# A hybrid attention step in which the sample's window attention runs inside the prompt's last three tiles, and the first output projection between the last tile's units

**Profiler page.** One profiled execution on the slowest core, in us unless ns is written; L12 is line 12 of the kernel. 1 busy time (PEld: TensorE's weight loads), 2 busy tenths in 40 slices (PEclk: granted clock), 3 DMA queues, 4 the chain that ended last, 5 costly groups with the idle time before them and its releaser, 6 DMA issues. The chain is left out here.

```text
span 2389.0 us, 27673 instructions
## 1 busy us (share of the span) xinstructions
PE 2104.7 (88%) x9960; PEld 1049.5 (44%) x9960; DVE 838.7 (35%) x2196; ACT 623.3 (26%) x1395; POOL 222.1 (9%) x330
## 2 busy tenths in 40 slices
PE   7999979989788787879998999998998888888786
PEld 3555545563233333345544556554555333333233
DVE  2554555541210111123425766643553221011114
ACT  2444431111110111123325555521111111011114
POOL 0010101101111111100000000010001111111103
PEclk9999989989998999989999999998998999899899
DMA  6000027358999999975551010355528999999997
GB/s 235 19 10 19 5 81 270 114 226 351 419 418 419 420 418 415 404 279 170 135 90 23 14 27 14 106 183 184 223 99 317 419 419 418 419 417 416 417 393 303
DMA packets 177036, 580.97 MB, mean 243 GB/s; under 512 B 80098, under 2 KB 84802, under 8 KB 125970
## 3 DMA queue, kind: packets, MB, share of 16 engines
q1 hardware_dynamic: 91410, 501.76, 53.1%
q10 hardware_dynamic: 64160, 35.42, 5.0%
q0 software_dynamic: 21328, 41.99, 4.7%
HBM read 541.39 MB, written 73.37 MB: 257 GB/s over the span
## 5 line engine op out<-in xcount | busy, mean ns | idle before, releaser
L1600 PE MATMUL m_ps_gu<-ring,m_xT 128*64 128x512 f32 x2080 | 511.7, 649 | 103.0 <-issue 99.7
L1600 PEld LDWEIGHTS m_ps_gu<-ring,m_xT 128*64 128x64 f32 x2080 | 174.9, 149 | 434.2 <-issue 429.9
L1609 PE MATMUL m_ps_y<-ring,m_hT 128*64 128x512 f32 x1040 | 249.0, 623 | 68.3 <-DVE m_hT L1451 67.7
L1445 DVE TENSOR_TENSOR m_h<-m_act,m_ps_gu 128x256 f32<-128x256 f32 x64 | 27.0, 422 | 596.2 <-ACT m_act L1182 596.2
L1499 PE MATMUL m_ps_y<-w_o,oT_all 128*128 128x512 f32 x512 | 233.3, 605 | 3.3 <-PEq L179 3.3
L591 PE MATMUL a_ps_q<-a_w,a_hT 128*128 128x512 f32 x384 | 189.2, 608 | 3.8 <-DMA a_w<-swa_w_qkv 3.8
L1182 ACT ACTIVATE m_act<-m_ps_gu 128x256 f32<-128x256 f32 x64 | 24.5, 383 | 561.3 <-PE m_ps_gu L1600 561.3
L1609 PEld LDWEIGHTS m_ps_y<-ring,m_hT 128*64 128x64 f32 x1040 | 71.6, 142 | 200.7 <-issue 120.1
L2363 PE MATMUL h_ps_s<-h_kT,h_qT 96*128 96x512 f32 (+3 forms) x384 | 152.4, 507 | 7.0 <-ACT h_p L2216 3.9
L1099 POOL DMA_INDIRECT expert_rows<-m_y,m_rows_i x64 | 64.5, 1007 | 871.8 <-DVE m_y L1455 844.0
L1499 PEld LDWEIGHTS m_ps_y<-w_o,oT_all 128*128 128x128 f32 x512 | 95.8, 194 | 108.1 <-issue 108.1
(11 more groups left out here) (417 smaller groups left out, 2583.1 us busy)
## 6 DMA issues: line engine op xcount, KB each, us to landing
ring<-moe_w_down SPq DMA_DIRECT2D x130, 1024.0 KB, 23.3
ring<-moe_w_gate SPq DMA_DIRECT2D x124, 1024.0 KB, 21.3
ring<-moe_w_up SPq DMA_DIRECT2D x124, 1024.0 KB, 24.0
ring<-expert_rows SPq DMA_DIRECT2D x16, 1024.0 KB, 9.3
x_ffn<-misc ACTq DMA_DIRECT2D x18, 512.0 KB, 5.0
normed<-m_y ACTq DMA_DIRECT2D x18, 512.0 KB, 6.4
places<-mla_pages SPq DMA_DIRECT2D x28, 272.0 KB, 3.7
a_w<-swa_w_qkv SPq DMA_DIRECT2D x12, 512.0 KB, 11.3
```

Of the source, the lines that this page charges most:

```text
L1600: ins = eng.matmul(gu_now[r], xT_now[:, i, r], w[:, slot, s, 0:2, DE * i:DE * i + DE], start=i == 0, stop=i == KC - 1)
L1609: ins = eng.matmul(ps_y[r, n, :], hT[:, i, r], w[:, slot, s, 2, D * i + 512 * n:D * i + 512 * n + 512], start=i == 0, stop=i == 1)
```

**Old kernel.**

- time, median of 3 runs: 2384.77 us (2383.7 to 2387.47)
- profiled execution: time, span: 2391.07 us, 2389.0 us
- TensorE busy: 2104.7 us (88%)
- VectorE, ScalarE, GpSimd busy: 838.7, 623.3, 222.1 us
- mean DMA rate: 243 GB/s

**Reference program.**

```python
hp, hs = rms_norm(xp, norm_attn[0]), rms_norm(xs, norm_attn[0])
q, k, v = split(hp @ w_qkv + b_qkv)              # 16 query heads, 4 key heads of 64
sc = q @ kk.T / 8 + bias                          # prompt: blocks of 128, this block and the one before
m = maximum(max(sc), sinks); p = exp(sc - m)
o = (p / (sum(p) + exp(sinks - m))) @ vv
ap = o @ w_o + b_o
# sample: the same with kk = [buf_k (128 rows), k (4 rows)], vv likewise; gives a_s, and kk[4:], vv[4:] as outputs
xp, xs = xp + ap, xs + a_s
f = hier_moe(rms_norm(concat(xp, xs), norm_ffn[0]), ...)   # 64 experts, top 2
...
```

**Change tried.** The sample's rows are normalised, projected (with tile 5 of 0 to 7), scored (tile 6) and finished (tile 7) inside the prompt's tiles; all of their turnings, scores and values pass through ps_t as further rounds. The stage swa_sample_attention and its barrier are gone. w_o and the PSUM tile of the output projection are reserved before the attention, and the transfers of w_o and of the caches' copies are issued from the attention's own queue; the first prompt tile's output projection (16 products) is made between the units of the last, by the table FILL. In the last tile the scores are made two units ahead. The tail starts with the addition to that finished product. The diff, cut:

```diff
-        ps_q = c.ps("ps_q", [P, 2, 512])
+        ps_q = space["ps_y"]
...
+            HS_AT = PT - 4
+            FILL = ((0, 0), (0, 0), (0, 1), (1, 1), (1, 1), (1, 1), (1, 1), (2, 1))
...
-            for t in range(PT):
+            for t in range(PT - 1):
                 m = PAIRS * t
                 order += ([("r1", t - 1)] if t else []) + [("p", m), ("p", m + 1), ("q1", t), ("p", m + 2), ("p", m + 3)]
-                order += [("r0", t), ("p", m + 4), ("p", m + 5)] + ([("k", t + 1), ("q0", t + 1)] if t + 1 < PT else []) + [("p", m + 6)]
-                order += ([("h0", t + 2)] if t + 2 <= PT else []) + [("p", m + 7)] + ([("h1", t + 2)] if t + 2 <= PT else [])
-            order += [("r1", PT - 1)]
+                if t == HS_AT:
+                    order += [("hs", 0)]
+                if t == PT - 2:
+                    order.insert(len(order) - 2, ("ss", 0))
+                    order += [("ss", 1)]
+                order += [("r0", t), ("p", m + 4), ("p", m + 5)] + [("k", t + 1)] + ([("sq", 0)] if t == PT - 3 else []) + [("q0", t + 1), ("p", m + 6)]
+                order += ([("h0", t + 2)] if t + 2 < PT else []) + [("p", m + 7)] + ([("h1", t + 2)] if t + 2 < PT else [("ss", 2)])
+            order += [("r1", PT - 2), ("q1", PT - 1), ("p", LAST), ("sp", 0), ("p", LAST + 1), ("sp", 1), ("p", LAST + 2), ("pn", 0), ("p", LAST + 3)]
+            order += [("sv", 0), ("p", LAST + 4), ("r0", PT - 1), ("p", LAST + 5), ("p", LAST + 6), ("so", 0), ("p", LAST + 7), ("r1", PT - 1)]
...
+                eng.wait_ge(smp_done, 4)
+                eng.wait_ge(vn_clear, 1)
+                for b in range(NB):
+                    rows = slice(NT * b, NT * b + NT)
+                    eng.dma_start(vn[rows, b, :], vS[rows, :]).then_inc(vn_in, 16)
+                for n in range(2):
+                    for k in range(0, KC, 2):
+                        cols = slice(512 * n, 512 * n + 512)
+                        eng.dma_start(w_o[:, k:k + 2, cols], io["swa_w_o"][0].rearrange("(c p) n -> p c n", p=P)[:, k:k + 2, cols]).then_inc(wo_in[n], 16)
...
+                for name, src, _ in made:
+                    eng.dma_start(dst[name][:, 0:WIN - NT, :], io[src][0].rearrange("b w g d -> b w (g d)")[:, NT:, :]).then_inc(space["caches_out"], 16)
...
+                exps(LAST)
+                turned("r1", PT - 2)
+                turned("q1", PT - 1)
+                for i in range(PAIRS):
+                    if i + 1 < PAIRS:
+                        exps(LAST + i + 1)
+                    if i == 3 or i == 6:
+                        exp_sinks(PT - 1, i // 4)
+                    pT_out(LAST + i)
+                    if i < 2:
+                        probs_sample(i)
+                    if i == 2:
+                        eng.wait_ge(t_made, rounds["pn", 0] + 1)
+                        eng.copy(pnT, ps_t[0:NS, 0:P]).then_inc(t_done, 1)
+                    if i == 4:
+                        turned("r0", PT - 1)
+                    if i == 6:
+                        sample_rows(eng, eng.copy, 1)
...
+                def maxima_sample(n):
+                    nb = min(3, NB - 3 * n)
+                    at = slice(3 * n, 3 * n + nb)
+                    eng.wait_ge(t_made, rounds["ss", n] + 1)
+                    eng.tensor_tensor(ssum[:, at, :], ps_t[:, 0:nb * NK].rearrange("p (b k) -> p b k", b=nb),
+                                      sbias[:].unsqueeze(1).to_broadcast([P, nb, NK]), ALU.add).then_inc(t_done, 1)
+                    eng.wait_ge(t_done, rounds["ss", n] + 1)
+                    ch.link(eng.tensor_reduce(snm[:, at], ssum[:, at, :], AX.X, ALU.max, negate=True))
+                    ch.link(eng.tensor_scalar(ses[:, at], snm[:, at], sinkr[:], 0.0, ALU.add, ALU.min))
+                    ch.link(eng.tensor_scalar(snm[:, at], ses[:, at], sinkr[:], None, ALU.subtract))
+                    eng.sem_inc(s_max, 1)
...
                 def project_sample(k):
                     if k == 0:
-                        eng.wait_ge(t_done, rounds["h1", PT] + 1)
-                        eng.wait_ge(q_done, 2 * PT)
+                        eng.wait_ge(t_done, rounds["hs", 0] + 1)
+                        eng.wait_ge(q_done, 2 * (PT - 2) - 1)
                     for n in range(3):
-                        ins = eng.matmul(ps_q[NS * n:NS * n + NS, PT % 2, :], hT[:, PT % 2, k, 0:NS], w[:, k, 512 * n:512 * n + 512],
+                        ins = eng.matmul(ps_q[NS * n:NS * n + NS, 3 * (PT - 2) % 2, :], hS[:, k, :], w[:, k, 512 * n:512 * n + 512],
                                          start=k == 0, stop=k == KC - 1)
                     if k == KC - 1:
                         ins.then_inc(qkv_made, 1)
...
+                def scores_sample(n):
+                    if n == 0:
+                        eng.wait_ge(cache_in, 80)
+                        eng.wait_ge(spread, 2 * KVH)
+                    eng.wait_ge(t_done, rounds["ss", n])
+                    for b in range(3 * n, min(3 * n + 3, NB)):
+                        a = (b % 3) * NK
+                        for g in range(KVH):
+                            r = slice(HD * (g % 2), HD * (g % 2) + HD)
+                            ins = eng.matmul(ps_t[32 * g:32 * g + 32, a:a + NK], qs[r, b, g // 2, :], kc[r, b, g // 2, :],
+                                             start=True, stop=True)
+                    ins.then_inc(t_made, 1)
...
+                def values_sample():
+                    eng.wait_ge(vn_in, 16 * NB)
+                    eng.wait_ge(t_done, rounds["sv", 0])
+                    for g in range(KVH):
+                        eng.matmul(ps_t[32 * g:32 * g + 32, :].rearrange("p (b d) -> p b d", b=NB), pnT[:, 32 * g:32 * g + 32],
+                                   vn[:, :, HD * g:HD * g + HD], start=True, stop=False)
+                    for b in range(NB):
+                        for g in range(KVH):
+                            ins = eng.matmul(ps_t[32 * g:32 * g + 32, HD * b:HD * b + HD], spT[:, b, 32 * g:32 * g + 32],
+                                             vc[:, b, HD * g:HD * g + HD], start=False, stop=b == NB - 1)
+                    ins.then_inc(t_made, 1)
...
+                        if g == 1 and t == PT - 2:
+                            scores_sample(0)
...
+                scores(LAST)
+                scores(LAST + 1)
+                values(LAST // 2 - 1)
+                r_turn(PT - 2, 1)
+                q_turn(PT - 1, 1)
+                out = 0
+
+                def first_rows(n):
+
+                    nonlocal out
+                    for _ in range(n):
+                        half, k = out // KC, out % KC
+                        if k == 0:
+                            eng.wait_ge(wo_in[half], 16 * KC // 2)
+                            eng.wait_ge(q_done, 2 * PT)
+                        eng.matmul(ps_q[:, half, :], oT_all[:, place_of(0), k, :], w_o[:, k, 512 * half:512 * half + 512],
+                                   start=k == 0, stop=k == KC - 1)
+                        out += 1
+
+                for i in range(PAIRS):
+                    if i + 2 < PAIRS:
+                        scores(LAST + i + 2)
+                    if i == PAIRS - 1:
+                        eng.wait_ge(copied, 4)
+                    turn(LAST + i)
+                    first_rows(FILL[i][0])
+                    if i < 2:
+                        p_turn_sample(i)
+                    if i == 2:
+                        pn_turn()
+                        values(LAST // 2)
+                    if i == 3:
+                        values_sample()
+                    if i == 4:
+                        values(LAST // 2 + 1)
+                        r_turn(PT - 1, 0)
+                    if i == 6:
+                        values(LAST // 2 + 2)
+                        o_turn_sample()
+                    first_rows(FILL[i][1])
                 values(NU // 2 - 1)
                 r_turn(PT - 1, 1)
+                first_rows(2 * KC - out)
-        reserve_projection(nc, outer, space, 0)
-        swa_sample_attention(nc, io, dram, cst, oT_all, space["w_o"], space["caches_out"], stack, q, klast, v, sink, (kc, vc, sbias, owner, cache_in), ps_t, ps_q[:, 0], ps_q[:, 1].rearrange("p (a j) -> p a j", a=4), ps_o,
-                             [ps_s[:, n // 2, n % 2, :] for n in range(4)])
...
                 elif i == 0:
-                    project(i, 0)
-                    project(i, 1)
+                    if layer:
+                        project(i, 0)
+                        project(i, 1)
+                    else:
+                        eng.sem_inc(yo_made, 1)
+                        eng.sem_inc(yo_made, 1)
...
+                    reserve_projection(nc, outer, space, layer)
+                    space["ps_y"] = outer.enter_context(nc.psum_tensor("ps_y0", [P, 2, 512], F32))
```

More of the change, by code:

```diff
@@ L222, in swa_attention_phase @@
             c = Phase(nc, inner, "a_")
-            w = c.sb("w", [P, KC, QKV])
+            w_o = space["w_o"]
```

(157 more changed lines are left out.)

256 lines of the change are left out of this document (85 added, 171 removed).

**Forecast.** TensorE was taken to bound the attention up to tile 6. Last tile from about 314, 40 us to 354, some 6 more to the tail near 360, router's turning near 375.5: 7 us gained, 2377.5 us, range 2369 to 2387.

**After the run.** Run time stayed within half a per cent, up by 0.49%.

The kernel after takes 2394.32 us (median of 6 runs, 2392.64 to 2401.86) against 2385.67 us before (also 6 runs): a ratio of 1.0049, 95% interval 1.0036 to 1.0062. It is slower, by 8.7 us between the medians and by 11.7 us (8.6 to 14.8) by the ratio. The profiled execution after took 2392.64 us; that of the kernel before, 2391.07 us, was 5.4 us above its median, so the two spans (2391.0 and 2389.0 us) show little of the difference. What lies behind the router's first turning, where both kernels have the same work, took 2006.4 us in the trace before and 1997.6 us in the trace after (1997.6 to 2007.7 us in all eight traces of this case). The marks up to that turning show the difference.

The account below looks back on a forecast made before the run.

Parts of the forecast that it names:

- Work added to the tiles before the last: Tiles 5 and 6: projection, small work and waits, less a turning that falls away; last tile begins about 314, not 302.37.
- 2.5 us of small work: Tiles 5 and 6: small turnings and scores of the sample, estimated to add 2.5 us.
- less 1.3 us: Tiles 5 and 6: 1.3 us saved because the padded sample tile's turning falls away.
- The projection: Tiles 5 and 6: the sample's projection, 48 passes at 1.92/12 us, adds 7.7 us.
- The term of 3 us for the waits: Tiles 5 and 6: waits for five more rounds of ps_t, estimated to add 3 us.
- The five new uses of the PSUM tile: Tiles 5 and 6: five more rounds of ps_t, whose waits were put at 3 us in all.
- The last tile: Tile 7: 40 us, from about 314 to 354, then some 6 us of products and barrier; tail starts near 360.
- The 8.9 us of holes: Last tile before the change: TensorE busy 30.12 of 39 us, leaving 8.9 us of holes.
- the product of the first tile would mostly fill holes: Last tile: five rounds of ps_t (7 us) and three quarters of the 15.89 us product mostly fill holes.
- The tail's start: Tail: loads take 7 to 8 us instead of 12.6; router's first turning about 15.5 us after the start, near 375.5.
- The way to the other side: Loads stay at 12.6 us, new rounds stall units, last tile takes 50 us: about 2392 us; chance of slower 0.1.
- The gain that was forecast: Router's first turning near 375.5 instead of 382.61: 7 us gained, everything behind moving along; chance of faster 0.65.

**Why the prediction was wrong.**

The prediction was 2377.5 us, 7 us faster; the kernel became slower, by 8.7 us between the medians and 11.7 us by the ratio. The main cause is that the spread sample work makes TensorE wait, and then run at half clock. The sample's turnings and scores pass through the one PSUM tile that the prompt's units also need, in one fixed order, and its maxima stand ahead of the prompt's on VectorE. With three edits that leave all work in its tiles (the sample's first maximum one unit later on VectorE, the turning of its queries later on TensorE, and idle turnings, whose result nobody reads, while TensorE waits at the last tile's start and behind the next three units) the ratio to the kernel before fell from 1.0049 (1.0036 to 1.0062) to 1.0003 (0.9989 to 1.0018).

- **Work added to the tiles before the last: the step that failed first.** The forecast added 11.9 us: 7.7 us of projection, 2.5 us of small work, 3 us of waits, less 1.3 us. The projection was right, 7.5 us. But the three tiles before the last became longer by 22.5 us together. The term of 3 us for the waits was mis-sized: the new waits of the two tiles ahead of the last took 8.0 us. One took 2.50 us (VectorE copies the queries and keys out in nine pieces) and another 4.88 us: there VectorE took a prompt unit's scores, made at 287.6 us, only at 295.3 us, since the sample's maximum stood ahead of them in its program. The five new uses of the PSUM tile were priced by an average; what counts is which engine's next instruction each one blocks.
- **TensorE's clock was not priced at all.** Behind each of the two longer waits passes took twice as long (four in 3.62 us instead of 1.88), at a granted clock of 0.50. In the last tile the granted clock went to 0.50 behind a wait of 3.3 us and stayed at this level, 1.2 GHz, to 344 us; the scores of its units there stood 4.06 us apart. With idle turnings in that wait and behind the next three units, the clock of the stretch from 324 to 347 us rose from 0.64 to 1.00, the units stood 2.86 us apart, and the stretch from the start of the third-last tile to the router became 6.1 us shorter, though what TensorE waited for came no earlier. The Trainium skill's page "TensorE: Matmul & The Clock Gate" (Part 1, What's actually happening) says that "the default state is throttled, and activity releases the throttle". The trace agrees, with a granted clock of 0.64 without and 1.00 with the idle turnings in that stretch. The sample's own stage in the kernel before had held 20 such idle turnings (in the trace 12 in 1.53 us and 8 in 1.91 us), and they went with it.
- **The last tile.** The forecast gave it 46 us to the tail's start; it took 51.3. The 8.9 us of holes that it counted there in the kernel before were 6.9: TensorE's last work in the attention ended at 337.0 us, and the other 2.0 us to 339 lay behind it. That the product of the first tile would mostly fill holes held by about a half: of some 14 us, 5.9 us lengthened the tile, by the traces with the product in the tile (49.9 us) and back in the tail (44.0 us). The granted clock of the tile differed too, 0.83 and 0.77, so this share is rough.
- **The tail's start: right in kind.** The forecast said that the saved product would not count in full, because it had covered loads. TensorE stood 14.06 us where it had made the product for 15.89 us. The first turning for the router came 18.1 us after the tail's start, 15.5 were forecast and 20.4 was the time before: the loads took 8.8 us instead of the 7 to 8 forecast, and the sample's projection took 5.53 us instead of 3.66, much of it at the lower clock (0.68 granted from 388 to 394 us). Moving the product showed no gain in time: with it back in the tail the ratio was 1.0050 (1.0036 to 1.0065).
- **The way to the other side** that the prediction named (a last tile of 50 us, new rounds that stall units, loads that stay at 12.6 us, 2392 us) came near the time, in part by luck. The units were stalled, but of the 17.9 us by which the first turning for the router missed the forecast (393.4 instead of 375.5 us) 10 lay ahead of the last tile, and the loads did not stay at 12.6 us.
- **The gain that was forecast is not there without the waits either.** With the three edits the time equals that of the kernel before. The two tiles ahead of the last then still cost 14.4 us more than before instead of 11.9, and the first turning for the router came 18.3 us after the tail's start instead of 15.5.

What each edit gives by itself rests on single traces: with VectorE's order changed alone, the idle turnings alone and the later turning of the queries alone the ratios were 1.0036, 1.0035 and 1.0042, and their intervals overlap that of the kernel after. No run took away the wait of 3.3 us at the last tile's start itself.

**What to carry to other kernels.**

Work of a latency-bound stage that is spread over a busy stage still brings its waits with it. Before moving it, list for each new step which engine's next instruction it blocks, through a shared buffer or by its place in that engine's program, and put it where that instruction has slack. Count also what the moved work leaves bare: here the sample's projection had filled holes of the last tile, and the product had covered the loads of the tail.

**What the hardware showed that was not expected.**

One wait of 3.3 us on TensorE cost more than its own length: behind it the granted clock was 0.50, the 1.2 GHz level, from 332 to 344 us in the kernel after, and holding the clock there made the stretch 6.1 us shorter. The length of the wait alone does not set such a loss. In the kernel that differed only in the place of the sample's query turning, TensorE waited the same 3.3 us at the last tile's start, and the clock was back at 1.00 from 334 us on, 5 us behind the wait. Behind a wait of 2.42 us in the tile before, two passes took 1.74 us in the kernel with VectorE's order alone changed, and 1.02 us in the kernel with all three edits. Each of these is one profiled execution.
